# Attention in a two-layer encoder kernel: scores ahead of the wait for the exponential, bias sums ahead of a copy, filler products taken out

## The chip, the core and the metric

The kernel runs on one core of a Trainium2 chip. The core has a matrix engine (PE; its weight loads are listed as PEld), a vector engine (DVE), a scalar engine (ACT), a general engine (POOL) and a queue that issues transfers (SP). Each runs its own list of instructions in order, and they wait for one another through semaphores. The metric is the time of one execution on the device in microseconds.

## What is computed

A hybrid encoder trunk of two layers on 512 tokens and 16 meta tokens with 1024 channels. Layer 0 mixes tokens with an mLSTM and a retention, layer 1 with a neighbourhood attention; each layer ends in a mixture of 16 experts. The change lies in the attention of layer 1:

```
def odd_mixer(u, w_in, q_norm_g, k_norm_g, rpb, w_out):
    ...
    def row_block(r):
        ...
        s_band = jnp.einsum('bqhd,brkhd->bhqrk', q_row, k_band).astype(f32)
        ...
        s_band = jnp.where(col_in[:, None, :], s_band + bias, -jnp.inf)
        ...
        s_meta = jnp.einsum('bqhd,bkhd->bhqk', q_row, km).astype(f32)
        p = jax.nn.softmax(jnp.concatenate([s_meta, s_band], axis=-1), axis=-1).astype(v.dtype)
        v_flat = v_band.reshape(bsz, wr * GRID_W, NA_HEADS, NA_HEAD_DIM)
        return (jnp.einsum('bhqk,bkhd->bqhd', p[..., :N_META], vm)
                + jnp.einsum('bhqk,bkhd->bqhd', p[..., N_META:], v_flat))
```

There are 16 heads of 64 channels. Each token sees a window of the token grid and all meta tokens.

## The kernel before

The class `Attention` cuts the work into 8 groups (4 blocks of 128 tokens times 2 halves of the heads) of 4 pairs of heads, 32 pairs in all. Of each pair, every engine does one step:

- PE, `scores` (L1967): for both heads the product of 128 queries with 256 keys, into banks 0 and 1 for even pairs, 2 and 3 for odd ones.
- DVE, `scores` (L1843, L1847): adds the bias, writes the sum to one of three buffers `P` and takes the row's extreme; `neg` counts pairs that are through. Every two pairs take a new bias tile that a transfer brings (`load_bias`, L1764); `bias_in` tells of its landing. The first two tiles are loaded early by ACT, the others by SP, the third one behind eight small transfers (L1803).
- ACT, `weights` (L1775): the exponential of both heads with its row sums; `exp` counts pairs.
- PE, four transposes of `P` (L2016) into bank 4 or 5; `turned` counts pairs.
- DVE for even pairs (L1886), ACT for odd ones (L1791): copies the turned weights to one of two buffers `PT`; `copied` and `copied_act` count them.
- PE, `values` (L1989): four products of turned weights and values. For the first pair of a group it is preceded by a product with zeros over the whole bank (L1982).

Once per group the meta tokens are served: `meta_scores` (L1959) on PE, their maxima (L1829, L1830) and shift (L1855) on DVE, their exponential `meta_weights` (L1781) on ACT, a transpose (`turn_meta`, L1995), a copy (L1877), and `meta_values` (L2001), 512 columns wide. At the end of a group DVE sums up (L1861 to L1863) and scales the result (L1867).

The order on each engine is written out by hand in a loop over pairs `p`. On PE it was: wait for the copy of pair p-2, a filler, wait for the exponential of p, transposes of p, scores of p+2, values of p-1. The filler (L2013) multiplies weights that lie in the ring into the bank that the transposes then overwrite; nobody reads it. On DVE it was: copy of pair p if even, sums of pair p+2, and then what a group needs. DVE's sums of pair q wait for the transposes of q-3, since they share a buffer. Two wide products (`warm`, L143) stand ahead of the loop in either kernel.

Of the kernel before, what the change touches and what calls it, by code (L numbers as in the profile page):

```python
# [55 lines left out]
def trunk(nc, a, out, upto=99, dbg=None):  # L56

    ctx = ExitStack()
    with ctx:
# [18 lines left out]
        ident = sb("ident", [128, 128])  # L78
        gcol = sb("gcol", [128, 6, KB])
        bank = [ctx.enter_context(nc.psum_tensor(f"bank{i}", [128, 512], F32)) for i in range(8)]  # L80
# [45 lines left out]
        def high(x):  # L126

            if x.tensor.name != "ring":  # L130
                return bass.AP(rounded[x.tensor.name], x.offset, x.ap)
            slot, offset = divmod(x.offset, KB * BLK)
            return bass.AP(ring_rounded[slot], offset, [(KB * BLK, 128)] + list(x.ap[1:]))
# [120 lines left out]
        halves = [Halves(i) for i in range(2)]  # L254
# [1447 lines left out]
        class Attention:  # L1702
# [64 lines left out]
            def act(self, act, step):  # L1767
                def weights(q):
                    g, _, j, _ = self.pair(q)
                    if j == 0 and g >= 2:  # L1770
                        act.wait_ge(self.comb, g - 1)
                    act.wait_ge(self.neg, q + 1)
                    for i in range(2):
                        x = self.P[q % 3][:, self.W * i:self.W * i + self.W]
                        ins = act.activation(x, x, ACT.Exp, bias=self.mn[:, g % 2, j + i:j + i + 1], scale=-1.0,  # L1775
                                             accum_out=self.sum[:, g % 2, j + i:j + i + 1])
                    ins.then_inc(self.exp, 1)

                def meta_weights(g):
                    act.wait_ge(self.sub, g + 1)  # L1780
                    act.activation(self.Pm[g % 2], self.Pm[g % 2], ACT.Exp).then_inc(self.meta_exp, 1)  # L1781

                weights(0)
                for p in range(self.PAIRS):
                    if p + 1 < self.PAIRS:
                        weights(p + 1)
                    if p % 2:
                        act.wait_ge(self.turned, p + 1)
                        if p >= 2:
                            act.wait_ge(self.pv, p - 1)  # L1790
                        act.activation(self.PT[p % 2], bank[4 + p % 2][:, :], ACT.Copy).then_inc(self.copied_act, 1)  # L1791
                    if p % 4 == 3:
                        meta_weights(p // 4)

            def load(self, sp):
                sp.wait_ge(self.prep, 2)
# [25 lines left out]
            def dve(self, dve, step):  # L1822
                def by_head(x):

                    return x.rearrange("p (h k) -> p h k", h=8)

                def meta_maxima(g):
                    dve.wait_ge(self.s_meta, g + 1)
                    step(dve.tensor_copy(self.Sm[g % 2], bank[0][:, self.W:self.W + 8 * NM]))  # L1829
                    step(dve.tensor_reduce(self.mx[:, g % 2], by_head(self.Sm[g % 2]), AX.X, ALU.max))  # L1830

                def scores(q):
                    g, _, j, _ = self.pair(q)
                    dve.wait_ge(self.product, 2 * q + 2)
                    if j == 0:
                        meta_maxima(g)
                    c = q // 2
                    dve.wait_ge(self.bias_in[c % 2], 16 * (c // 2 + 1))
                    if q >= 3:
                        dve.wait_ge(self.turned, q - 2)  # L1840
                    for i in range(2):
                        w = slice(self.W * i, self.W * i + self.W)
                        ins = dve.tensor_tensor_reduce(self.P[q % 3][:, w], bank[2 * (q % 2) + i][:, 0:self.W],  # L1843
                                                       self.bias_at(c)[:, 2 * (q % 2) + i], -1.0, 3e38, ALU.add, ALU.min,
                                                       self.mn_grid[:, q % 2, i:i + 1])
                    step(ins)
                    dve.scalar_tensor_tensor(self.mn[:, g % 2, j:j + 2], self.mx[:, g % 2, j:j + 2], -1.0, self.mn_grid[:, q % 2],  # L1847
                                             ALU.mult, ALU.min).then_inc(self.neg, 1)

                def meta_shift(g):  # L1850

                    if g >= 2:
                        dve.wait_ge(self.p_turned, g - 1)
                    dve.wait_ge(self.neg, 4 * g + 4)
                    dve.tensor_tensor(by_head(self.Pm[g % 2]), by_head(self.Sm[g % 2]),  # L1855
                                      self.mn[:, g % 2].unsqueeze(2).broadcast_to([128, 8, NM]), ALU.add).then_inc(self.sub, 1)

                def sums(g):
                    dve.wait_ge(self.exp, 4 * g + 4)
                    dve.wait_ge(self.meta_exp, g + 1)  # L1860
                    step(dve.tensor_reduce(self.sum_meta, by_head(self.Pm[g % 2]), AX.X, ALU.add))  # L1861
                    step(dve.tensor_tensor(self.total, self.sum[:, g % 2], self.sum_meta, ALU.add))
                    step(dve.reciprocal(self.rinv, self.total))  # L1863

                def scale(g):
                    dve.wait_ge(self.o_meta, g + 1)
                    dve.tensor_tensor(self.place(g).rearrange("p (h e) -> p h e", h=8),  # L1867
                                      bank[6 + g % 2][:, :].rearrange("p (h e) -> p h e", h=8),
                                      self.rinv.unsqueeze(2).broadcast_to([128, 8, AD]), ALU.mult).then_inc(self.comb, 1)

                def take_meta_weights(g):
                    dve.wait_ge(self.p_turned, g + 1)
                    if g + 1 < self.GROUPS:
                        dve.wait_ge(self.product, 8 * g + 14)
                    if g:
                        dve.wait_ge(self.o_meta, g)
                    dve.tensor_copy(self.PmT, bank[1][:, self.W:self.W + 128]).then_inc(self.p_taken, 1)  # L1877

                scores(0)
                scores(1)  # L1880
                for p in range(self.PAIRS):
                    if p % 2 == 0:
                        dve.wait_ge(self.turned, p + 1)
                        if p >= 2:
                            dve.wait_ge(self.pv, p - 1)
                        dve.tensor_copy(self.PT[p % 2], bank[4 + p % 2][:, :]).then_inc(self.copied, 1)  # L1886
                    if p % 4 == 0 and p:
                        take_meta_weights(p // 4 - 1)
                    if p + 2 < self.PAIRS:
                        scores(p + 2)  # L1890
                    if p % 4 == 2:
                        meta_shift(p // 4)
                    if p % 4 == 0 and p:
                        sums(p // 4 - 1)
                    if p % 4 == 2 and p > 2:
                        scale(p // 4 - 1)
                take_meta_weights(self.GROUPS - 1)
                sums(self.GROUPS - 1)
                scale(self.GROUPS - 1)
# [52 lines left out]
            def pe(self, pe):  # L1952
# [18 lines left out]
                def copied(q):  # L1971

                    pe.wait_ge(self.copied_act if q % 2 else self.copied, q // 2 + 1)
# [33 lines left out]
                    scores(q)  # L2007
                warm(pe, 7, 2)
                for p in range(self.PAIRS):
                    if p >= 2:  # L2010
                        copied(p - 2)
                    w = halves[1].weights(6)[0](0)
                    pe.matmul(bank[4 + p % 2][:, :], high(w[:, 0:128]), high(w), start=True, stop=True)  # L2013
                    pe.wait_ge(self.exp, p + 1)
                    for m in range(4):
                        ins = pe.transpose(bank[4 + p % 2][:, 128 * m:128 * m + 128], self.P[p % 3][:, 128 * m:128 * m + 128],  # L2016
                                           ident[:, :])
                    ins.then_inc(self.turned, 1)
                    if p % 4 == 0 and p:
                        turn_meta(p // 4 - 1)  # L2020
                    if p + 2 < self.PAIRS:
                        if (p + 2) % 4 == 0:
                            meta_scores((p + 2) // 4)
                        scores(p + 2)
                    if p:
                        values(p - 1)
                    if p % 4 == 1 and p > 1:
                        meta_values(p // 4 - 1)
# [285 lines left out]
```

## Time and profile before

| | us |
|---|---|
| median of three runs | 2119.13 |
| lowest and highest of them | 2118.44, 2125.38 |
| the profiled execution | 2119.82 |
| its span, first to last instruction | 2117.7 |
| attention, first to last filler (L2013) | 1336.9 to 1428.7 |
| PE busy, whole span | 1940.7 |
| DVE busy, whole span | 1423.6 |
| ACT busy, whole span | 1070.7 |

The page gives busy times over the whole span. For a change in one stage one reads the windows (busy time of each engine and the granted clock of PE in one stretch), the timeline (instructions of one engine in order of time, equal ones merged, with the idle time ahead and what ended it in brackets), and from the differences of starts what each step takes on an engine that is never idle. The granted clock is 1.00 at 2.4 GHz and 0.50 at 1.2 GHz.

### The profile page before, as it was taken

How to read it: one execution, taken by the hardware profiler on the slowest of the kernel's cores; microseconds unless marked ns; L12 is line 12 of the kernel's file. 1: busy time of each engine (PE TensorE's matmuls, PEld its weight loads, DVE VectorE, ACT ScalarE, POOL GpSimd, SP SyncE). 2: the span in 40 equal slices, each digit the busy share in tenths (PEclk: the TensorE clock that was granted, in tenths of full speed). 3: DMA queues.
4: the chain of work that ended last, by engine and by line, in shares of the span. 5: the costliest groups of instructions: out<-in, count | busy, mean ns of one | idle time of the engine just before them, and what ended most of it. 6: DMA issues, size and time to landing. Idle time of an engine off the chain costs nothing. (4 is left out here: it accounts for less than half of the span.)

```text
span 2117.7 us, 24191 instructions
## 1 busy us (share of the span) xinstructions
PE 1940.7 (92%) x9150; PEld 1264.7 (60%) x9150; DVE 1423.6 (67%) x1482; ACT 1070.7 (51%) x957; POOL 507.1 (24%) x198
## 2 busy tenths in 40 slices
PE   6999999779399999999994999998759999999998
PEld 3777755457266666666663777675636666666664
DVE  4736245542789888898983553453479898988886
ACT  3350222311377777777753122341057777777774
POOL 1000000010124243333402220000014453636351
PEclk9999976878699999999996999999779999999999
DMA  5221220014399999999964212342549999999993
GB/s 173 80 78 42 83 80 13 1 41 163 144 367 380 389 382 388 379 384 385 387 258 145 79 41 80 102 149 81 201 149 371 382 384 387 383 386 379 389 378 143
DMA packets 151811, 487.37 MB, mean 230 GB/s; under 512 B 17060, under 2 KB 25764, under 8 KB 151752
## 3 DMA queue, kind: packets, MB, share of 16 engines
q1 hardware_dynamic: 137168, 452.13, 56.4%
q0 software_dynamic: 7168, 17.32, 3.7%
q10 hardware_dynamic: 7416, 17.12, 2.2%
q8 instruction: 39, 0.64, 0.1%
q14 instruction: 20, 0.16, 0.0%
HBM read 467.56 MB, written 17.30 MB: 229 GB/s over the span
## 5 line engine op out<-in xcount | busy, mean ns | idle before, releaser
L627 DVE TENSOR_TENSOR ring_r<-ring,arena_r 128x4096 fp32r<-128x4096 f32 x192 | 841.2, 4420 | 13.2 <-ACT arena_r L622 12.8
L545 PE MATMUL bank<-arena_r 128*66 128x512 f32 x3072 | 759.1, 394 | 1.7 <-DVE arena_r L641 1.7
L622 ACT ACTIVATE arena_r<-ring 128x4096 fp32r<-128x4096 f32 x192 | 692.5, 3624 | 54.2 <-PE bank L545 27.1
L545 PEld LDWEIGHTS bank<-arena_r 128*66 128x66 f32 x3072 | 418.2, 137 | 286.2 <-issue 3.5
L545 PE MATMUL bank<-ring_r,arena_r 128*66 128x512 f32 x1536 | 396.9, 394 | 0.0
L545 PEld LDWEIGHTS bank<-ring_r,arena_r 128*66 128x66 f32 x1536 | 204.9, 137 | 132.3 <-DVE ring_r L627 0.4
L152 PE MATMUL bank<-ring_r 128*128 128x512 f32 x896 | 216.9, 393 | 0.0
L152 PEld LDWEIGHTS bank<-ring_r 128*128 128x128 f32 x896 | 166.0, 188 | 35.4
L743 POOL DMA_INDIRECT out_h<-arena,small x16 | 88.0, 5497 | 290.8 <-ACT arena L665 290.8
L731 POOL DMA_INDIRECT arena<-h_normed,small x32 | 130.2, 4068 | 28.7 <-POOL small L728 27.7
L152 PE MATMUL bank<-ring_r,arena_r 128*128 128x512 f32 (+1 forms) x488 | 119.9, 406 | 17.4 <-DVEq L123 11.7
L235 DVE TENSOR_TENSOR ring_r<-ring,ring_r 128x4096 fp32r<-128x4096 f32 x18 | 79.6, 4423 | 71.5 <-ACT ring_r L230 70.9
L152 PE MATMUL bank<-ring_r,uT_r 128*128 128x512 f32 (+1 forms) x496 | 125.2, 394 | 0.0
L728 POOL COPY small<-small 66x1 uint32 (+1 forms) x32 | 98.6, 3083 | 91.6 <-DVEq L123 81.2
L152 PEld LDWEIGHTS bank<-ring_r,arena_r 128*128 128x128 f32 (+1 forms) x488 | 82.3, 170 | 51.5 <-DVEq L123 12.1
L743 POOL DMA_INDIRECT h_mid<-arena,small x16 | 24.1, 1509 | 355.1 <-ACT arena L665 355.1
L1112 POOL TENSOR_TENSOR small<-small 16x1 f32<-16x1 f32 (+1 forms) x16 | 12.2, 773 | 400.0 <-DVE small L1104 400.0
L706 DVE TENSOR_TENSOR arena_r<-bank,arena_r 128x264 fp32r<-128x264 f32 x64 | 27.7, 433 | 112.6 <-ACT arena_r L653 112.6
L739 POOL COPY small<-small 66x1 uint32 (+1 forms) x32 | 100.1, 3127 | 13.5 <-DMA h_mid<-arena,small 7.1
L152 PEld LDWEIGHTS bank<-ring_r,uT_r 128*128 128x128 f32 (+1 forms) x496 | 82.8, 167 | 32.1
L648 ACT ACTIVATE arena<-bank 66x512 f32<-66x512 f32 x64 | 34.5, 590 | 120.4 <-PE bank L545 120.4
L230 ACT ACTIVATE ring_r<-ring 128x4096 fp32r<-128x4096 f32 x18 | 65.1, 3616 | 37.5 <-PEq L248 25.9
(274 smaller groups left out, 1716.3 us busy)
## 6 DMA issues: line engine op xcount, KB each, us to landing
ring<-in_expert_w_gate SPq DMA_DIRECT2D x64, 2048.0 KB, 10.9
ring<-in_expert_w_up SPq DMA_DIRECT2D x64, 2048.0 KB, 11.4
ring<-in_expert_w_down SPq DMA_DIRECT2D x64, 2048.0 KB, 10.2
ring<-in_even_w_in SPq DMA_DIRECT2D x8, 2048.0 KB, 9.3
ring<-in_odd_w_in SPq DMA_DIRECT2D x6, 2048.0 KB, 8.6
uT<-in_rpb_tiles SPq DMA_DIRECT2D x14, 512.0 KB, 3.8
ring<-in_even_w_out SPq DMA_DIRECT2D x2, 2048.0 KB, 8.4
arena<-h_mid ACTq DMA_DIRECT2D x8, 512.0 KB, 5.4
```

The lines of the kernel that those rows point to most:

```text
L152: ins = pe.matmul(ps, high(still[a_](k)), high(moving[b_](k)), start=start and first, stop=stop and last)
L230: act.activation(high(ring[:, h]), ring[:, s], ACT.Copy).then_inc(self.hi, 1)
L235: eng.tensor_tensor(high(ring[:, s]), ring[:, s], part(ring[:, h]), ALU.subtract).then_inc(self.lo, 1)
L545: ins = pe.matmul(bank[banks[half]][0:CAP, :], high(lhs[a_](4 * rows + k)), high(w(k)), start=(rows == 0 and (a_, b_, k) == (0, 0, 0)), st ...
L622: act.activation(high(self.wh[self.HIGH_OF[j]]), ring[:, s], ACT.Copy).then_inc(self.w_hi, 1)
L627: dve.tensor_tensor(high(ring[:, s]), ring[:, s], part(self.wh[self.HIGH_OF[j]]), ALU.subtract).then_inc(self.w_lo, 1)
L648: act.activation(self.sg[:, half * BLK:half * BLK + BLK], bank[2 * half][0:CAP, :], ACT.Silu).then_inc(self.silu, 1)
L706: dve.tensor_tensor(high(self.hTl[:, 4 * half:4 * half + 4]), bank[6][:, 0:4 * CAP].rearrange("p (k c) -> p k c", k=4), part(self.hTh[:, 4 ...
L728: pool.tensor_copy(self.idxg, self.idx[:, bass.ds(e, 1)]).then_inc(self.idx_g, 1)
L731: pool.indirect_dma_start(out=self.xs, out_offset=None, in_=self.normed, in_offset=bass.IndirectOffsetOnAxis(ap=self.idxg, axis=0)).then_i ...
L739: pool.tensor_copy(self.idxs, self.idx[:, bass.ds(e, 1)]).then_inc(self.idx_s, 1)
L743: pool.indirect_dma_start(out=self.resid, out_offset=bass.IndirectOffsetOnAxis(ap=self.idxs, axis=0), in_=self.y_sb, in_offset=None, compu ...
```

## The change

On PE the filler goes, and the scores of pair p+2 (with `turn_meta` and `meta_scores` ahead of them where they fall due) move ahead of the wait for the exponential of pair p and its transposes; a wait for the sums of pair p on DVE comes ahead of them, which frees the banks that they write. On DVE the copy of turned weights moves behind the sums of pair p+2, and the meta shift comes one pair earlier. On ACT the meta exponential comes one pair earlier, ahead of the copy.

```
@@ -1784,13 +1784,13 @@
                 for p in range(self.PAIRS):
                     if p + 1 < self.PAIRS:
                         weights(p + 1)
+                    if p % 4 == 2:
+                        meta_weights(p // 4)
                     if p % 2:
                         act.wait_ge(self.turned, p + 1)
                         if p >= 2:
                             act.wait_ge(self.pv, p - 1)
                         act.activation(self.PT[p % 2], bank[4 + p % 2][:, :], ACT.Copy).then_inc(self.copied_act, 1)
-                    if p % 4 == 3:
-                        meta_weights(p // 4)
@@ -1879,17 +1879,17 @@
                 for p in range(self.PAIRS):
+                    if p % 4 == 0 and p:
+                        take_meta_weights(p // 4 - 1)
+                    if p + 2 < self.PAIRS:
+                        scores(p + 2)
+                    if p % 4 == 1:
+                        meta_shift(p // 4)
                     if p % 2 == 0:
                         dve.wait_ge(self.turned, p + 1)
                         if p >= 2:
                             dve.wait_ge(self.pv, p - 1)
                         dve.tensor_copy(self.PT[p % 2], bank[4 + p % 2][:, :]).then_inc(self.copied, 1)
-                    if p % 4 == 0 and p:
-                        take_meta_weights(p // 4 - 1)
-                    if p + 2 < self.PAIRS:
-                        scores(p + 2)
-                    if p % 4 == 2:
-                        meta_shift(p // 4)
                     if p % 4 == 0 and p:
                         sums(p // 4 - 1)
@@ -2007,21 +2007,21 @@
                 for p in range(self.PAIRS):
-                    if p >= 2:
-                        copied(p - 2)
-                    w = halves[1].weights(6)[0](0)
-                    pe.matmul(bank[4 + p % 2][:, :], high(w[:, 0:128]), high(w), start=True, stop=True)
-                    pe.wait_ge(self.exp, p + 1)
-                    for m in range(4):
-                        ins = pe.transpose(bank[4 + p % 2][:, 128 * m:128 * m + 128], self.P[p % 3][:, 128 * m:128 * m + 128],
-                                           ident[:, :])
-                    ins.then_inc(self.turned, 1)
+                    if p + 2 < self.PAIRS or p % 4 == 0:
+                        pe.wait_ge(self.neg, p + 1)
                     if p % 4 == 0 and p:
                         turn_meta(p // 4 - 1)
                     if p + 2 < self.PAIRS:
                         if (p + 2) % 4 == 0:
                             meta_scores((p + 2) // 4)
                         scores(p + 2)
+                    if p >= 2:
+                        copied(p - 2)
+                    pe.wait_ge(self.exp, p + 1)
+                    for m in range(4):
+                        ins = pe.transpose(bank[4 + p % 2][:, 128 * m:128 * m + 128], self.P[p % 3][:, 128 * m:128 * m + 128],
+                                           ident[:, :])
+                    ins.then_inc(self.turned, 1)
                     if p:
                         values(p - 1)
```

On PE at pairs 3 and 4 stood before (bank numbers tell the pairs; `at_copied` is the copy by DVE, `at_copied_act` that by ACT):

```order
L2013 MATMUL bank5<-ring3_r 128x512 [waits at_copied_act]
L2016 MATMUL bank5<-ident,ring 128x128 [waits at_exp]
L2016 MATMUL bank5<-ident,ring 128x128 x3
L1967 MATMUL bank2<-arena 128x256
L1967 MATMUL bank3<-arena 128x256
L1989 MATMUL bank6<-arena,ring 128x64 [waits at_copied]
L1989 MATMUL bank6<-arena,ring 128x64 x3
L2013 MATMUL bank4<-ring3_r 128x512 [waits at_copied]
L2016 MATMUL bank4<-ident,ring 128x128 [waits at_exp]
```

The same place on PE in the changed kernel, where the transposes are L2022:

```order
L1967 MATMUL bank2<-arena 128x256 [waits at_neg]
L1967 MATMUL bank3<-arena 128x256
L2022 MATMUL bank5<-ident,ring 128x128 [waits at_exp,at_copied_act]
L2022 MATMUL bank5<-ident,ring 128x128 x3
L1989 MATMUL bank6<-arena,ring 128x64 [waits at_copied]
L1989 MATMUL bank6<-arena,ring 128x64 x3
L1995 MATMUL bank1<-ident,uT 128x128 [waits at_meta_exp,at_neg]
L1967 MATMUL bank0<-arena 128x256
```

The scores of pair 5 (banks 2 and 3) moved ahead of the transposes of pair 3 (bank 5), and no filler is left.

On DVE at pair 2, from its copy to the sums of pair 4, stood before (the bias tile of pair 4 is in `uT`, and `at_bias_in0` tells of its landing):

```order
L1886 COPY ring<-bank4 128x512 [waits at_pv,at_turned]
L1829 COPY uT<-bank0 128x128 [waits at_s_meta,at_product]
L1830 TENSOR_REDUCE small<-uT 128x8 [waits dve_step]
L1843 ISA ring,small<-bank0,uT 128x256 [waits at_turned,at_bias_in0,dve_step]
L1843 ISA small 128x1
```

The same place on DVE in the changed kernel, where the copy is L1892:

```order
L1829 COPY uT<-bank0 128x128 [waits at_s_meta,at_product]
L1830 TENSOR_REDUCE small<-uT 128x8 [waits dve_step]
L1843 ISA ring,small<-bank0,uT 128x256 [waits at_turned,at_bias_in0,dve_step]
L1843 ISA small 128x1
L1843 ISA ring,small<-bank1,uT 128x256
L1843 ISA small 128x1
L1847 SCALAR_TENSOR_TENSOR small<-small 128x2 [waits dve_step]
L1892 COPY ring<-bank4 128x512 [waits at_pv,at_turned]
```

The copy of pair 2 now stands behind the wait for the bias tile of pair 4.

## Rows read from the trace of the kernel before

**Rows 1.** Page, part 1: busy time, share of the span, instructions of each engine.

```profile
PE 1940.7 (92%) x9150; PEld 1264.7 (60%) x9150; DVE 1423.6 (67%) x1482; ACT 1070.7 (51%) x957; POOL 507.1 (24%) x198
```

**Rows 2.** Windows: stretch, length; PE, PEld, DVE, ACT, POOL busy; clock; DMA share; GB/s.

```profile
1369.00:1381.00 12.00, 11.98 (x81) 8.86 (x81) 7.26 (x30) 5.42 (x19) 0.00 (x0) 1.00 0.33 89
```

**Rows 3.** Timeline of PE in one steady group: start, length, line, operation, shape.

```profile
1369.80 0.48 PE L2013 MATMUL bank<-ring_r 128*128 128x512 f32 x1
1370.12 0.60 PE L2016 MATMUL bank<-ident,ring 128*128 128x128 f32 x4
1370.64 0.70 PE L1967 MATMUL bank<-arena 64*128 64x256 f32 x4
1371.28 1.10 PE L1989 MATMUL bank<-arena,ring 128*128 128x64 f32 x8
1372.19 0.47 PE L2013 MATMUL bank<-ring_r 128*128 128x512 f32 x1
1372.64 0.66 PE L2016 MATMUL bank<-ident,ring 128*128 128x128 f32 x4
1373.32 0.33 PE L1995 MATMUL bank<-ident,uT 128*128 128x128 f32 x1
1373.58 0.70 PE L1967 MATMUL bank<-arena 64*128 64x256 f32 x4
...
1381.83 0.48 PE L2013 MATMUL bank<-ring_r 128*128 128x512 f32 x1
```

**Rows 4.** Timeline of DVE at pair 2; brackets: idle before, and what ended it.

```profile
1342.80 0.69 DVE L1886 COPY ring<-bank 128x512 f32<-128x512 f32 x1 [1.00 <-PE bank L2016]
...
1346.46 0.42 DVE L1843 CUSTOM_DVE_ANT_0 ring<-bank,uT 128x256 f32<-128x256 f32 x1 [1.56 <-DMA uT<-in_rpb_tiles]
...
1347.35 0.28 DVE L1855 TENSOR_TENSOR uT<-uT,small 128x128 f32<-128x128 f32 x1
```

**Rows 5.** Timeline of SP's issues ahead of that.

```profile
1336.82 5.41 SPq L1803 DMA_DIRECT2D arena<-arena  x8
1342.67 6.24 SPq L1764 DMA_DIRECT2D uT<-in_rpb_tiles  x3
```

**Rows 6.** Timeline of PE at pairs 3 and 4.

```profile
1346.53 1.10 PE L1989 MATMUL bank<-arena,ring 128*128 128x64 f32 x8
...
1348.61 0.65 PE L2016 MATMUL bank<-ident,ring 128*128 128x128 f32 x4 [0.69 <-ACT ring L1775]
...
1351.10 0.48 PE L2013 MATMUL bank<-ring_r 128*128 128x512 f32 x1
```

**Rows 7.** Timeline of PE where it resumes after standing still at full clock.

```profile
421.03 0.46 PE L1398 MATMUL bank<-arena 16*128 16x128 f32 x2 [1.25 <-DVE arena L1466]
...
1332.24 1.05 PE L1959 MATMUL bank<-small,arena 128*128 128x32 f32 x8 [1.54 <-POOLq L123]
...
1433.47 4.49 PE L1499 MATMUL bank<-ident,arena 16*128 16x16 f32 x40 [0.90 <-DVEq L123]
```

**Rows 8.** Windows in other stages, columns as in rows 2.

```profile
284.00:288.00 4.00, 4.00 (x14) 3.21 (x14) 2.27 (x5) 1.30 (x5) 0.00 (x0) 0.50 0.00 0
300.00:304.00 4.00, 4.00 (x27) 3.15 (x27) 1.75 (x5) 0.00 (x0) 0.00 (x0) 1.00 0.02 4
424.00:428.00 4.00, 4.00 (x16) 3.33 (x15) 0.00 (x0) 0.00 (x0) 0.00 (x0) 0.50 0.00 0
440.00:444.00 4.00, 4.00 (x23) 4.00 (x22) 3.02 (x5) 1.44 (x2) 0.89 (x1) 0.55 0.00 0
444.00:448.00 4.00, 1.02 (x10) 0.78 (x8) 4.00 (x6) 2.79 (x3) 3.80 (x2) 1.00 0.00 0
...
1335.00:1336.00 1.00, 1.00 (x2) 0.34 (x1) 0.96 (x8) 0.23 (x1) 0.00 (x0) 0.50 0.95 250
```

**Rows 9.** Timeline of PE where the clock rose.

```profile
292.68 5.74 PE L1172 MATMUL bank<-arena 128*128 128x512 f32 x8
...
438.22 6.80 PE L1499 MATMUL bank<-ident,arena 16*128 16x16 f32 x40 [7.38 <-DVEq L123]
```

## Prediction

> **What bounds the kernel now.** The page comes first: PE is busy for 92% of the span [rows 1], so the attention of the second layer, some 100 of 2118 us, can only give what it holds itself. Its busy time by stretches comes next: in 12 us of the steady part PE is busy for 11.98 at a granted clock of 1.00, DVE for 7.26 and ACT for 5.42 [rows 2]. Whether PE does needed work there, the order of PE's instructions in time tells [rows 3]. A group is four pairs of heads, and it lasts from the filler at 1369.80 to the one at 1381.83, 12.03 us. Each pair holds a filler (L2013), the four transposes (L2016), the scores of the pair after next (L1967) and the values of the pair before (L1989). From one start to the next, a filler takes 0.32 us, transposes 0.52, scores 0.64, values 0.91. Twice in the group PE also waits: the filler at 1372.19 is 0.45 us ahead of its transposes instead of 0.32, so the exponential came 0.13 late, and the transposes at 1372.64 are 0.68 ahead of L1995 instead of 0.52, another 0.16 for the meta tokens' exponential. So PE bounds the steady part, and the fillers are a tenth of it.
>
> The first pairs are different. DVE's score of pair 4 waits for its bias tile, which lands so late that the instruction starts at 1346.46 after 1.56 us of waiting [rows 4]. SP issues that tile at 1342.67, behind eight small transfers that take it from 1336.82 on [rows 5]. Nothing in the change touches this: the instant 1346.46 stays.
>
> **The change, part by part.** *Fillers gone, scores and waits in another order on PE.* Per steady group four fillers of 0.32 and the two waits of 0.13 and 0.16 go: 1.57 us, so a group takes 10.46. The waits go because the scores of pair p+2 (0.64) now stand ahead of the transposes that need the exponential of pair p, and the meta exponential is sent one pair earlier on ACT. The price of the new wait of PE for the bias sums of pair p is nothing in the steady part: those were made two pairs earlier, some 4 us. The 0.13 could survive, since the first exponential of a group still waits for the scaling of an earlier group on DVE; that is 0 to 0.9 us for seven groups, and I take 0. DVE (7.26) and ACT (5.42) keep their work and have room in 10.46 us. Pairs 4 to 31 are seven groups: 7 x 1.57 = 11.0 us.
>
> *Bias sums ahead of the copy on DVE.* In the steady part the copy comes some 0.9 us later and is needed a whole pair later, so it costs nothing. At pair 2 it is different. Before, DVE copied the turned weights of pair 2 at 1342.80, ahead of its wait for the bias tile [rows 4]. Now the copy stands behind that wait. The sum of pair 4 starts at 1346.46 and holds DVE until 1347.35, the copy then takes 0.69 [rows 4]: the copy is done at 1348.05. PE needs it for the values of pair 2. PE used to start these at 1346.53 [rows 6]; without four fillers of 0.32 it is there at about 1345.3. So PE, which before stood still for only 0.69 us at 1348.6 for an exponential [rows 6], now stands for about 2.7 us, between 2.3 and 3.1. By itself this costs little: values of pair 2 from 1348.1, then 0.26 for the turned meta weights (1373.32 to 1373.58 [rows 3]), 0.64 for scores, 0.52 for transposes and 0.91 for values brings PE to 1351.35; the kernel before had this much done at 1351.10 [rows 6]. So it loses 0.3 us here. With an undisturbed clock the sum is 11.0 - 0.3 = 10.7 us less.
>
> *The clock in that stall.* Here I expect most of the gain to go. Where PE stood still at full clock for 1.25 and 1.54 us (ahead of 421.03 and 1332.24 [rows 7]), the granted clock was 0.50 soon after: in 424 to 428 and in 1335 to 1336 [rows 8]. After 0.90 us, ahead of 1433.47, PE went on through its transposes undisturbed [rows 7], and after the 0.69 above too. A stall of 2.7 us lies on the side of the falls. What the lower of the two levels (1.2 instead of 2.4 GHz) costs, two stretches of the same lines L1203 and L1199 tell: 27 products in 4 us at 1.00, 14 at 0.50, with PE busy all the time [rows 8], a ratio of 1.93. If the whole steady group is stretched by it, a group costs 10.46 x 0.93 = 9.7 us more; if the scores are not (four of 0.64), 7.3.
>
> How long it stays down decides. In 284 to 288 the clock was at 0.50 with PE busy for the whole time on 128-row products of 129 columns, and it rose after the 512-column products of L1172 that start at 292.68 [rows 8, 9]. Attention without fillers consists of such narrow products, but for one pair in four, where the zeroing product and the meta tokens' values are 512 columns wide (L1982, L2001), right behind scores and transposes. It also rose in 440 to 444, when PE ran transposes alone [rows 8, 9]. So each group has one place at which the clock may return, and I take it that it does at the first or second: one group and a bit, 11 us, is paid. Bounds: half a group (4 us) to all that is left (about 6.9 groups, 50 to 67 us).
>
> The Trainium skill, page "TensorE: Matmul & The Clock Gate", section "Part 4: PE-mode transpose", says that transposes do not count as PE work for the clock. By that rule a quarter of what is left on PE here would do nothing for the clock, and it would not return. The stretch 440 to 448, where it rose from 0.50 to 1.00 with nothing but transposes on PE, does not agree.
>
> **The sum.** The profiled execution took 2119.8 us, 0.7 above the median, so sums made against it stand for the median within that. 2119.8 - 10.7 + 11 = 2120 us.
>
> **The rivals.** *A: the clock holds.* Then the reorder gives its whole 10.7 us: 2109, from 2106 to 2113. For it: a stall that falls partly beside dense work, and 0.90 and 0.69 us of standing still did no harm. Against it: two gaps, both shorter than 2.7 us, that were each followed by a fall.
>
> *B, my forecast: it falls in the stall and comes back one or two groups later.* 2119.8 - 10.7 + 4 to 19: 2113 to 2129.
>
> *C: it falls and stays down for most of the attention.* This is the case on the slow side: its place is the stall at 1345 to 1348, its price 7.3 to 9.7 us a group, and beyond two groups it turns the change into a loss. Down to the end of attention it gives 2119.8 - 10.7 + 50 to 67 = 2159 to 2176, 2168 in the middle. For it: the stretch from 284 on, in which full-time narrow products did not bring the clock back, and the fillers, which were the one wide product of each pair and are gone. Against it: the wide products once per group. The skill's rule on transposes would lead here; the trace speaks against that rule, so it adds nothing to the chance.
>
> **How the numbers follow.** A 0.22, B 0.45, C 0.33. The predicted time is B's, 2120 us. B alone would reach from 2113 to 2129. For 8 in 10 the range takes in A down to 2109 and C up to its middle: 2109 to 2168; what is left out is the upper half of C (0.16) and the edge of A (0.04). About 0.3% (6.4 us) is what a measurement of this kernel can tell from no change, so "faster" begins below 2112.8 and "slower" above 2125.5. Faster: nearly all of A and the lowest edge of B, 0.23. Same: the greater part of B, 0.34. Slower: C and the upper part of B, 0.43.
>
> **What would show each step.** PE's rows in time: no L2013, and a steady group, from one L1982 to the next, of about 10.5 us at a clock of 1.00; if it is above 11.5 at 1.00, a wait that I put at nothing is there, and the releaser of the transposes or of the values names it. The stall: PE's values of pair 2 should wait for the DVE copy until about 1348.1; if the wait is under 1 us, the step on the order of DVE is wrong. The clock: the stretches behind 1348 at 0.50, for one to two groups. At 1.00 all the way the run should be near 2109 (A), at 0.50 to the end of attention near 2168 (C). If the time is changed outside of attention by more than 1 us, it has a cause that I did not see.

## The result, and the profile after

The changed kernel took 2112.64 us, the median of 20 runs (2108.45 to 2125.47), beside 2120.45 us for the kernel before in 20 runs (2114.92 to 2135.53). The ratio estimated from all these runs is 0.9972, with a 95% interval from 0.9958 to 0.9985 (the two medians alone would give 0.9963). So it is a little faster, by 0.28%, where the prediction said 2120 and no change. The 20 times lie in two bunches: 14 from 2108.45 to 2114.91, and 6 from 2120.40 to 2125.47, with nothing between. PE's granted clock, as a mean over each run, goes with them: 0.934 to 0.938 in the first bunch, 0.929 to 0.932 in the second. There is a trace for either bunch: the profiled execution of 2108.45, shown here, which is the fastest of the 20, and one of 2121.61 (experiment 2).

| us, from the traces | before | after |
|---|---|---|
| attention, first L1959 to first L1499 behind it | 1332.24 to 1433.47: 101.23 | 1326.46 to 1420.95: 94.50 |
| up to the first L1982 | 8.45 | 7.87 |
| groups, from L1982 to L1982 | 11.89, 12.01 to 12.02 six times | 15.65, 11.16, 10.31 five times |
| from the last L1982 | 8.80 | 8.27 |
| the span less attention | 2016.4 | 2011.8 |

The last row is code that the change does not touch. In the traces of the experiments it lies between 2013.1 and 2016.4, so it moves by a few us from one execution to the next, and attention is what has to be compared.

First the answer to [rows 1], from part 1 of the page of the kernel after (busy time, share, instructions of each engine): PE does less work, the others the same.

```profile
PE 1930.5 (92%) x9118; PEld 1259.6 (60%) x9118; DVE 1422.0 (68%) x1482; ACT 1071.4 (51%) x957; POOL 507.4 (24%) x198
```

The answer to [rows 3] is the timeline of PE in a steady group of the kernel after (start, length, line, operation, shape). The transposes are L2022 here.

```profile
1361.13 0.47 PE L1982 MATMUL bank<-uT_r 128*128 128x512 f32 x1
1361.44 1.00 PE L1989 MATMUL bank<-arena,ring 128*128 128x64 f32 x8
1362.28 1.08 PE L2001 MATMUL bank<-arena,uT 128*128 128x512 f32 x2
1363.19 0.97 PE L1959 MATMUL bank<-small,arena 128*128 128x32 f32 x8
1364.10 0.70 PE L1967 MATMUL bank<-arena 64*128 64x256 f32 x4
1364.73 0.66 PE L2022 MATMUL bank<-ident,ring 128*128 128x128 f32 x4
1365.22 1.00 PE L1989 MATMUL bank<-arena,ring 128*128 128x64 f32 x8
...
1371.44 0.48 PE L1982 MATMUL bank<-uT_r 128*128 128x512 f32 x1
```

From one L1982 to the next it is 10.31 us, and the window over just this stretch (columns as in [rows 2]) shows that PE waits for nothing in it: 10.31 busy of 10.31, at a clock of 1.00.

```profile
1361.13:1371.44 10.31, 10.31 (x79) 8.17 (x78) 7.10 (x31) 5.55 (x20) 0.00 (x0) 1.00 0.32 99
```

Then the start, which answers to [rows 4] and [rows 5]. The timelines of SP and of DVE in the kernel after: the bias tile of pair 4 is issued behind the eight transfers of L1803 as before, the sum of pair 4 waits for it, and the copy of pair 2 (L1892) now stands behind that.

```profile
1330.28 5.76 SPq L1803 DMA_DIRECT2D arena<-arena  x8
1336.49 6.87 SPq L1764 DMA_DIRECT2D uT<-in_rpb_tiles  x3
```

```profile
1340.51 0.42 DVE L1843 CUSTOM_DVE_ANT_0 ring<-bank,uT 128x256 f32<-128x256 f32 x1 [2.68 <-DMA uT<-in_rpb_tiles]
...
1341.40 0.69 DVE L1892 COPY ring<-bank 128x512 f32<-128x512 f32 x1
```

PE at the same place, in answer to [rows 6]: it stands 2.35 us ahead of the values of pair 2, released by that copy.

```profile
1339.13 0.66 PE L2022 MATMUL bank<-ident,ring 128*128 128x128 f32 x4
1342.14 1.97 PE L1989 MATMUL bank<-arena,ring 128*128 128x64 f32 x8 [2.35 <-DVE ring L1892]
1343.90 0.42 PE L1995 MATMUL bank<-ident,uT 128*128 128x128 f32 x1
1344.25 1.23 PE L1967 MATMUL bank<-arena 64*128 64x256 f32 x4
...
1349.98 0.78 PE L1982 MATMUL bank<-uT_r 128*128 128x512 f32 x1
...
1351.97 1.08 PE L2001 MATMUL bank<-arena,uT 128*128 128x512 f32 x2
```

The windows over it tell the clock. It fell while PE still stood (the trace's record of the granted clock has 0.50 from 1341.52), and PE went on at half speed: scores of 0.70 us for four records take 1.23. After 10.2 us it came back, at 1351.76: 1.8 us after the start of the L1982 above, and just ahead of the L2001.

```profile
1340.00:1344.00 4.00, 1.86 (x9) 1.86 (x9) 2.39 (x11) 2.49 (x9) 0.00 (x0) 0.69 0.29 100
1344.00:1348.00 4.00, 4.00 (x18) 3.06 (x17) 2.27 (x10) 1.19 (x5) 0.00 (x0) 0.50 0.44 137
1348.00:1352.00 4.00, 4.00 (x19) 3.20 (x18) 1.26 (x7) 1.64 (x6) 0.00 (x0) 0.53 0.09 14
1352.00:1356.00 4.00, 4.00 (x30) 3.08 (x30) 1.35 (x6) 0.13 (x1) 0.00 (x0) 1.00 0.36 124
```

### The profile page after: what moved, and what is told of

Its sections match the earlier page's. It is cut to its first block and busy times, and to the rows that moved or that the text cites. A ratio compares the mean times of both kernels' runs of the same rounds, so it can differ in the third digit from the quotient of the medians.

```text
span 2106.3 us, 24164 instructions
## 1 busy us (share of the span) xinstructions
PE 1930.5 (92%) x9118; PEld 1259.6 (60%) x9118; DVE 1422.0 (68%) x1482; ACT 1071.4 (51%) x957; POOL 507.4 (24%) x198
## 5 line engine op out<-in xcount | busy, mean ns | idle before, releaser
L627 DVE TENSOR_TENSOR ring_r<-ring,arena_r 128x4096 fp32r<-128x4096 f32 x192 | 841.2, 4420 | 14.6 <-ACT arena_r L622 14.2
```

The source lines that it names most:

```text
L627: dve.tensor_tensor(high(ring[:, s]), ring[:, s], part(self.wh[self.HIGH_OF[j]]), ALU.subtract).then_inc(self.w_lo, 1)
```

## The experiments

Line numbers in kernels with added lines are one or two higher than in the changed kernel; edits are against the changed kernel unless said otherwise. Ratios are to the kernel before, run beside each experiment. Where one execution is all there is, no ratio is given.

**1. The late bias tile.** SP issues the third tile ahead of the eight small transfers.

```
     def load(self, sp):
         sp.wait_ge(self.prep, 2)
+        self.load_bias(sp, 2)
         for h in range(AH):
             if h == 8:
-                for c in range(2, 5):
+                for c in range(3, 5):
```

> The changed kernel with one move: SP issues the bias tile of pair 4 ahead of the eight small transfers instead of behind them. Attention is measured from the first L1959 to the first L1499: 101.2 us before, 94.5 changed. Theory S (the stall of PE at pair 2 behind that tile, and nothing else, costs the clock): PE stands for less than 1 us at pair 2, the clock stays at 1.00 from the loop's start to its end, the first two groups take 10.3 like the others, attention about 88.3 us (94.5 less 5.3 and 0.9), run about 2106. Rival N (without fillers the narrow products cannot hold the clock whatever the waits are): a stretch at 0.50 again, attention above 92 us.

Measured: 2104.69 us (2102.81 to 2106.96), ratio 0.9912 [0.9889, 0.9935], lower than the median of either kernel; only experiment 8 has a lower one, and the two intervals overlap. Attention takes 87.44 us: 7.87, then groups of 9.45 and 10.31 six times, then 8.26. PE at pairs 3 to 5 (timeline):

```profile
1344.06 0.66 PE L2023 MATMUL bank<-ident,ring 128*128 128x128 f32 x4
1344.55 1.00 PE L1990 MATMUL bank<-arena,ring 128*128 128x64 f32 x8
1345.39 0.28 PE L1996 MATMUL bank<-ident,uT 128*128 128x128 f32 x1
```

No wait stands there, and the clock, which had fallen ahead of the loop, is at 1.00 from 1336.70 to the end of attention. So the stall comes from the late tile behind which the copy was put, and with its consequences it costs 94.50 - 87.44 = 7.1 us in the profiled execution.

**2. The changed kernel once more**, for the upper bunch of its times.

> The changed kernel once more, as it is, for a second trace of one execution. If the stall behind the late bias tile is fixed by the order, PE stands 2.3 to 2.4 us before the values of pair 2 again; the clock falls within 3 us of it, and only the length of the stretch at 0.50 (10 us in the first trace) differs: 10 us again (attention about 94.5) or about 20 (attention about 103 to 105, the upper cluster of its times, 2120 to 2125).

Measured: one execution, 2121.61 us. The same stall, of 2.40 us, and the same fall, but the windows show another end:

```profile
1346.80 1.97 PE L1989 MATMUL bank<-arena,ring 128*128 128x64 f32 x8 [2.40 <-DVE ring L1892]
```

```profile
1348.00:1352.00 4.00, 4.00 (x19) 3.13 (x18) 1.68 (x8) 1.27 (x7) 0.00 (x0) 0.50 0.55 136
...
1372.00:1376.00 4.00, 4.00 (x17) 3.25 (x18) 1.23 (x6) 1.77 (x6) 0.00 (x0) 0.50 0.13 16
1376.00:1380.00 4.00, 4.00 (x23) 2.78 (x23) 0.62 (x3) 0.00 (x0) 0.00 (x0) 0.82 0.35 115
```

The clock is at 0.50 for 30.7 us, from 1346.71 to 1377.43. It passes the first L1982 behind the stall (1354.63) and comes back 3.6 us after the second (1373.83). Groups are 15.70, 19.20, 12.04 and then 10.31; attention takes 104.33 us. The two traces of the same kernel differ in attention by 9.8 us, about the distance of the two bunches.

**3. The stall without the fall.** Three wide products, as the kernel has them ahead of the loop, in the stall.

```
                     ins.then_inc(self.turned, 1)
+                    if p == 3:
+                        warm(pe, 7, 3)
                     if p:
                         values(p - 1)
```

> The changed kernel with three wide products (the helper of L143, into bank 7, which nobody uses then) ahead of the values of pair 2, at the place of the stall; the stall of DVE and the order stay. Theory S: PE is busy instead of standing still, the clock stays at 1.00, and the price left is the time of the stall alone: attention about 90 to 91 us, run about 2109. Rival N: the clock falls behind it all the same, attention 94 us or more.

Measured: 2108.72 us (2106.59 to 2112.90), ratio 0.9937 [0.9913, 0.9960]. PE's timeline, and the window behind it:

```profile
1340.57 2.74 PE L143 MATMUL bank<-ident 128*128 128x512 f32 x6
1344.98 1.10 PE L1989 MATMUL bank<-arena,ring 128*128 128x64 f32 x8 [1.68 <-DVE ring L1892]
```

```profile
1344.00:1348.00 4.00, 3.02 (x25) 2.56 (x25) 2.72 (x15) 2.58 (x9) 0.00 (x0) 1.00 0.23 41
```

The products fill a part of the time for which PE waits, they shorten nothing, and the values start when the copy is there. But the clock is 1.00 throughout, and attention takes 90.40 us. The values of pair 2 are set by the tile, so the two traces are compared from there to the end of attention: 90.40 - 16.02 = 74.38 here, 94.50 - 15.68 = 78.82 in the kernel after, 104.33 - 15.75 = 88.58 in experiment 2. So 10.2 us at half clock cost 4.4 us, and 30.7 us cost 14.2.

**4. Wide products behind the stall** instead: the same two lines, put behind `values(p - 1)`.

> The changed kernel with three wide products (L143, bank 7) behind the values of pair 2, so behind the stall instead of in it; the tile stays late. If wide products are what brings the clock back, the stretch at 0.50 ends with them: 3 to 7 us instead of 10 to 31, and attention takes 94 to 97 us with their own time of 2.6 to 5.1. If they are not, 10 us or more at 0.50, attention 98 us or more.

Measured: one execution, 2110.74 us, attention 94.59. PE's timeline and windows:

```profile
1343.82 1.97 PE L1989 MATMUL bank<-arena,ring 128*128 128x64 f32 x8 [3.35 <-DVE ring L1892]
1345.58 4.43 PE L143 MATMUL bank<-ident 128*128 128x512 f32 x6
```

```profile
1344.00:1348.00 4.00, 4.00 (x11) 2.70 (x12) 0.61 (x5) 1.77 (x7) 0.00 (x0) 0.50 0.47 133
1348.00:1352.00 4.00, 4.00 (x21) 2.29 (x19) 1.07 (x7) 0.00 (x0) 0.00 (x0) 0.89 0.04 6
```

The stall is longer here (3.35 us), as the clock had not fallen ahead of the loop and PE came there earlier. The clock fell in it, at 1342.03, and was back at 1348.86, within the wide products: 6.8 us, the upper end of what was expected if they bring it back. They take 4.3 us, and from the values of pair 2 to the end it is 94.59 - 15.13 = 79.46 us, as in the kernel after (78.82) within a us.

**5. The parts of the change, each alone.** First the filler put back into the changed kernel, then (against the kernel before) the filler taken out alone.

```
                     if p >= 2:
                         copied(p - 2)
+                    w = halves[1].weights(6)[0](0)
+                    pe.matmul(bank[4 + p % 2][:, :], high(w[:, 0:128]), high(w), start=True, stop=True)
                     pe.wait_ge(self.exp, p + 1)
```

> The changed order with the fillers back, each ahead of the wait for the exponential. Theory S: four fillers of 0.32 a group come back and the waits stay away, so a steady group takes about 11.6 us (10.3 changed, 12.0 before); the stall at pair 2 shrinks by the fillers ahead of it to about 1.3 us, and if the clock holds attention takes about 98 us, run about 2117; with a fall about 102. Rival N: the clock stays at 1.00 because of the fillers. Rival O (the order, not the fillers, is what shortened the steady group): 10.3 to 10.8 us.

> The kernel before with nothing but its fillers taken out. If the gain is the fillers' own 0.32 a pair, a steady group takes about 10.7 us (the two waits of 0.13 and 0.16 stay). If the wait for the exponential takes their place, since it follows the scores by one pair less work of PE than in the changed order, about 11 to 12 us, with the releaser of the transposes ACT L1775. Theory S: here DVE copies pair 2 in time, but PE stands before the transposes of pair 4 for about 2 us, so the clock falls too. Attention 93 to 98 us, run 2112 to 2117.

Measured: 2119.24 us, ratio 0.9978 [0.9962, 0.9993], for the order with fillers; 2119.60 us, ratio 0.9994 [0.9972, 1.0016], for the fillers gone, whose times spread from 2110.65 to 2128.76. Neither lot of times is one bunch. Of the twelve runs with fillers six take 2112.35 to 2117.22 and six 2121.26 to 2122.21; the trace is of one of the latter (2121.40). With the fillers gone two take about 2110.7, five 2116.83 to 2119.75, five 2126.98 to 2128.76; the trace is of 2119.45. So the medians say little, and the parts are compared in the traces. Attention takes 102.78 and 101.53 us there, as long as before; for the second, 93 to 98 was expected. A steady group takes 11.43 and 11.49 us. So either alone gives 0.5 to 0.6 us a group, and both together 12.01 - 10.31 = 1.70: without the filler, the old order waits for the exponential, as PE's timeline with the fillers gone shows, first at pair 4 and then once in each steady group.

```profile
1347.73 0.93 PE L2014 MATMUL bank<-ident,ring 128*128 128x128 f32 x4 [2.56 <-ACT ring L1775]
...
1375.32 0.63 PE L2014 MATMUL bank<-ident,ring 128*128 128x128 f32 x4 [0.63 <-ACT ring L1775]
```

In both traces, the clock falls at the first pairs for 10.2 us. With the new order it does so although every pair has its wide filler (L2021); the stall in PE's timeline is 1.44 us, and the window behind it is at 0.50. Two more fillers pass at 0.50 before it comes back, at 1357.09. What the clock did in the six shorter runs no trace shows.

```profile
1344.42 0.50 PE L2021 MATMUL bank<-ring_r 128*128 128x512 f32 x1
1344.76 0.60 PE L2024 MATMUL bank<-ident,ring 128*128 128x128 f32 x4
1346.80 1.52 PE L1989 MATMUL bank<-arena,ring 128*128 128x64 f32 x6 [1.44 <-DVE ring L1892]
...
1350.04 0.79 PE L2021 MATMUL bank<-ring_r 128*128 128x512 f32 x1
...
1354.38 0.79 PE L2021 MATMUL bank<-ring_r 128*128 128x512 f32 x1
```

```profile
1347.00:1350.00 3.00, 3.00 (x13) 2.17 (x13) 0.58 (x5) 1.75 (x7) 0.00 (x0) 0.50 0.27 68
```

**6. DVE's part undone**: the copy ahead of the sums again. The meta shift stays where the change put it.

```
+                    if p % 2 == 0:
+                        dve.wait_ge(self.turned, p + 1)
...
                     if p % 4 == 0 and p:
                         take_meta_weights(p // 4 - 1)
                     if p + 2 < self.PAIRS:
                         scores(p + 2)
                     if p % 4 == 1:
                         meta_shift(p // 4)
-                    if p % 2 == 0:
-                        dve.wait_ge(self.turned, p + 1)
...
```

> The changed kernel with DVE's copy of turned weights put back ahead of the take of meta weights and the bias sums; PE and ACT as changed. If the copy behind the bias tile makes the stall, PE now does the values of pair 2 (0.91 us) ahead of it and stands 1.0 to 1.6 us, for the bias sums of pair 4, instead of 2.35; the clock falls in fewer executions. A steady group stays at 10.3 us, as the copy has a pair's time. Attention 89 to 94 us, run 2107 to 2112. Rival: the copy's place matters in the steady part (sums of a pair come 0.7 us later), group above 10.6 us and the run above the changed one.

Measured: 2113.06 us (2106.43 to 2120.39), ratio 0.9964 [0.9952, 0.9976], which cannot be told from the changed kernel's 0.9972. The trace is of the slowest of the eight runs: attention takes 104.14 us in it, with the clock at 0.50 for 27.3 us, from 1345.45 to 1372.75. PE's timeline shows why the stall did not go, and what a steady group has instead:

```profile
1344.09 0.33 PE L1995 MATMUL bank<-ident,uT 128*128 128x128 f32 x1 [2.32 <-DVE small L1847]
...
1400.86 0.63 PE L2022 MATMUL bank<-ident,ring 128*128 128x128 f32 x4 [0.48 <-ACT ring L1775]
```

PE passes the values of pair 2 and then waits 2.32 us for the sums of pair 4, which wait for the same tile. So the late tile makes a stall in either order of DVE; only its place differs. (In this trace the clock did not fall ahead of the loop, which brings PE there 1.6 us earlier.) And a steady group takes 10.85, not 10.31. With the copy ahead, the sums come later, and so does the scaling of an earlier group (L1867) behind them. ACT's exponential waits for that scaling, and the transposes wait 0.48 for the exponential. ACT's timeline has the same place:

```profile
1399.62 0.51 ACT L1775 ACTIVATE ring<-ring,small 128x256 f32<-128x256 f32 x1 [4.20 <-DVE arena L1867]
```

The order of DVE is worth 0.54 us a group.

**7. ACT's part undone**, on top of experiment 1, so that the late tile does not hide it: the meta exponential at `p % 4 == 3` again, behind the copy.

```
-                    if p % 4 == 2:
-                        meta_weights(p // 4)
                     if p % 2:
                         act.wait_ge(self.turned, p + 1)
...
+                    if p % 4 == 3:
+                        meta_weights(p // 4)
```

> The changed kernel with the early bias tile and ACT's meta exponential put back behind the copy, a pair later, as before. If that edit carried the 0.16 us a group that the prediction gave to it, a steady group takes 10.4 to 10.5 us; if PE's own move of the scores already covers it (PE asks for it a pair and a half later), 10.31 as without the edit.

Measured: one execution, 2134.62 us, attention 119.33. PE's timeline, and a window behind it:

```profile
1353.90 0.30 PE L1996 MATMUL bank<-ident,uT 128*128 128x128 f32 x1 [1.37 <-ACT uT L1781]
...
1365.75 0.30 PE L1996 MATMUL bank<-ident,uT 128*128 128x128 f32 x1 [1.37 <-ACT uT L1781]
1365.98 0.70 PE L1968 MATMUL bank<-arena 64*128 64x256 f32 x4
1366.61 1.12 PE L2023 MATMUL bank<-ident,ring 128*128 128x128 f32 x4
```

```profile
1367.00:1370.00 3.00, 3.00 (x16) 2.65 (x14) 2.12 (x10) 1.09 (x4) 0.00 (x0) 0.50 0.43 149
```

A group at full clock takes 11.85 us, 1.54 more than 10.31, of which 1.37 is the wait for the meta exponential; neither expectation allowed for that. The first of these waits left the clock alone; behind the second it fell, and it stayed down for 44.4 us, past two L1982. Groups of 19.20 and 19.21 follow. At full clock again, the same wait left it alone once more (1418.77) and took it once more (it fell at 1431.46). So in this execution the edit, of two lines on an engine with room, cost more than the rest of the change gains.

**8. The stand ahead of the loop.** [rows 7] had 1.54 us ahead of attention, a wait of PE for POOL's clearing. On top of experiment 1, that wait moves to the first product with zeros, which needs it.

```
+                    if q == 0:
+                        pe.wait_ge(self.clear, 1)
                     if j == 0:
                         pe.matmul(bank[6 + g % 2][:, :].rearrange("p (a c) -> p a c", a=4), high(self.zero),
...
                 pe.wait_ge(self.prep, 2)
-                pe.wait_ge(self.clear, 1)
                 meta_scores(0)
```

> The changed kernel with the early bias tile, and PE's wait for POOL's clearing moved from the start of attention to the first product with zeros, which is the first to read a cleared buffer. PE stood 1.54 us ahead of attention, 0.73 of it for POOL's two clears; now about 0.8. Theory (idle time ahead of narrow products is what pulls the clock down): at 0.8 us the clock holds at the start, L143 takes 1.7 us instead of 3.5, attention 87.4 - 1.7 = about 85.7 and the start 0.7 earlier, run about 2102 to 2103. Rival: the clock falls at the start all the same, run 2104.

Measured: 2103.85 us (2100.39 to 2107.60), ratio 0.9916 [0.9893, 0.9938], the same as experiment 1 within the intervals. The gap ahead of attention is 0.72 instead of 1.54, the clock does not fall there, and PE reaches the first L1982 after 6.34 instead of 7.87 us. But attention takes 88.18 us, not the 85.7 that this would give: PE now comes to the values before the copies are made.

```profile
1343.01 1.11 PE L1992 MATMUL bank<-arena,ring 128*128 128x64 f32 x8 [0.96 <-DVE ring L1893]
...
1348.53 0.66 PE L1992 MATMUL bank<-arena,ring 128*128 128x64 f32 x4 [0.78 <-DVE ring L1893]
```

**9. Two controls.** The early tile in the kernel before (the edit of experiment 1), and experiment 1 without the two wide products that either kernel has ahead of the loop (`- warm(pe, 7, 2)`).

> The kernel before with nothing but the early bias tile of pair 4. If the tile costs time only through the stall that the changed order builds on it, the gain here is what PE stands before the transposes of pair 4: 0.7 to 1.1 us, run 2119 to 2121, steady group 12.0. Rival: the tile's lateness costs the kernel before as much as the changed one, 5 to 7 us, run about 2114.

> The changed kernel with the early bias tile, and without the two wide products of L143 ahead of the loop. They take 3.5 us at a clock of 0.50 and 1.7 at 1.00. The idle 1.54 us ahead of attention can pull the clock to 0.50; what the loop itself does then shows whether it brings the clock back. Theory B (it does, behind the first wide product of a group): some 7 to 20 us at 0.50, costing 3 to 9, attention 87 to 94 us, run 2104 to 2111. Theory C (narrow products never bring it back): attention above 110 us, run above 2125. If the clock does not fall at the start, attention 84 to 86 us and run about 2102.

Measured: 2118.31 us, ratio 0.9993 [0.9983, 1.0002], and 2105.81 us, ratio 0.9949 [0.9930, 0.9967]. In the kernel before, the late tile costs 1.2 us of the first group (10.73 instead of 11.89 in the trace), which the runs cannot tell from nothing; its steady groups stay at 12.00 to 12.02. (Attention is 98.97 in that trace, 2.3 less than before, but 1.1 of this is a clock that did not fall ahead of the loop.) Without the wide products the clock fell at 1332.88 and was back at 1339.71, 1.5 us after the first L1982 (at 1338.20); attention took 87.94, half a us more than in experiment 1. Two of the six runs took 2111.80 and 2114.88, above all runs of experiment 1; no trace shows why.

## Why the prediction came out as it did

**The work of PE.** A steady group was put at 10.46 us and measures 10.31, without a wait; that the new wait for the bias sums costs nothing there was right. Without a fall of the clock, attention was put at 101.23 - 10.7 = 90.5 us, and experiment 3 has 90.40. In part this is luck. The seven groups of 1.57 us begin with pair 4, but the comparison that gave the 0.3 (up to 1351.10) has already passed that pair's step. From pair 5 on the prediction's own terms are 27 fillers and six times both waits, 10.4 us, and its sum 10.1. That a group saved 1.70 instead of 1.57 made up for it: beyond fillers and waits, the transposes take 0.49 us from start to start in the new order and took 0.52 in the old one.

**The stall.** It stands where the prediction put it, ahead of the values of pair 2 and released by DVE's copy. From the start of the sum to that of the copy 0.89 us were taken and 0.89 measured. It lasts 2.35 us instead of 2.7, inside the range of 2.3 to 3.1. The early tile takes it away, so its cause is shown.

**The fall of the clock** came in both traces of the changed kernel, as forecast, and in the loop without the stall (experiments 1, 8 and 9) it did not come. With the stall filled (experiment 3) it did not come either. But the rows that the forecast went by are weaker than it took them for. The gap of 1.25 us [rows 7] is in all 13 traces, and the clock fell behind it in seven; in that of the kernel after it was still 1.00 nine us later:

```profile
420.61 0.45 PE L1398 MATMUL bank<-arena 16*128 16x128 f32 x2 [1.25 <-DVE arena L1466]
```

The 0.90 us that "did no harm" was followed by a fall within 1.1 us in four of the 13. What bears the forecast out is the longer stalls: after those of 2.32, 2.35, 2.40, 2.56 and 3.35 us (experiments 2, 4, 5, 6 and the kernel after) it fell each time.

**The step that failed is the price of the cold stretch.** The prediction let the clock come back at the first or the second L1982 behind the stall and paid one price for both, "one group and a bit", 11 us, with half a group (4 us) as the lower bound. Both returns were seen, the first in the profiled execution and the second in experiment 2, but 11 us is the price of neither: the comparison behind experiment 3 gives 4.4 and 14.2. The price of a cold us was not at fault: 9.7 us a group of 10.46 + 9.7 makes 0.48 us for each us at 0.50, and the two stretches give 0.43 and 0.46. The length was. The stall stands ahead of the values of pair 2, and the next L1982 comes with the values of pair 4, half a group later, at 1349.98 after 1342.14. A return there is 8 us of cold work and the little until the clock has risen, not a group and more. If the bunches are the two traces, 14 of 20 runs came back there and 6 a group later, and the median lies in the cheaper bunch. With the prediction's own lower bound the sum would have been 2119.8 - 10.7 + 4 = 2113.

**The rivals.** The clock did not hold in either trace (A), though most of the lower bunch lies within A's 2106 to 2113: the time alone would not have told A from B. It did not stay down for most of attention (C): the longer stretch was 30.7 us, and no run was above 2125.5. What stood for C, the narrow products from 284 us on that did not bring the clock back, has no L1982 in it. (The share of transposes in what is left on PE, put at a quarter there, is nearer a fifth by the prediction's own terms, 2.3 of 10.46 us.)

**What was priced at the wrong place.** The copy behind the sums was said to cost nothing in the steady part. It does more: it gains 0.54 us a group (experiment 6). The meta exponential was given the 0.16 us that PE waited for it before; in the new order, in which its transpose stands ahead of the scores, leaving it where it was costs 1.54 us a group and the clock besides (experiment 7). The group came out near its sum because both were in the change.

**Outside attention** the prediction called more than 1 us a cause that it did not see. The traces of all the kernels, with the same code there, differ by up to 4.6 us (2011.8 to 2016.4), so that bound was too narrow for one execution against another.

**What stays open.** Why some executions come back at the first L1982 and others at the second was not settled: the products around both are the same. Nor is it shown that wide products are what brings the clock back. For it: in the loop's eight returns, in seven traces, it rose 1.4 to 5.7 us after an L1982, and in experiment 4 within wide products put there. Against it: in the kernel after it rose ahead of L2001, and in the order with fillers (experiment 5) two wide fillers passed at 0.50. That each of the 20 runs belongs to one of the two traces is an inference from the times and the mean clock: 20.5 us more at 0.50 in 2110 make it 0.005 lower, and the bunches average 0.936 and 0.930.

## What to carry to other kernels

When a stall may take the clock, find the places in the program at which it may come back, count from the stall to each, and price them one by one; here the first made 4 us and the second 14, where one price of 11 was expected for both. Before work is taken out of the bounding engine, look at the first rounds of its loop for what arrives late: the early tile, on top of the change, made a gain of 0.3% into one of 0.9%. And an order that spans several engines is one step: the filler and the order gave 0.5 to 0.6 us a group each alone and 1.70 together, and without DVE's or ACT's move 0.54 or 1.54 of that was lost.

## What the hardware showed that was not expected

- A wide product in each pair did not hold the clock over a stall of 1.44 us (the trace of the order with fillers, experiment 5), while 1.68 us of waiting right behind three wide products did no harm (experiment 3).
- The same short wait may take the clock or leave it. It fell behind the 1.25 us of [rows 7] in 7 of 13 traces, behind the 1.54 us ahead of attention in 7 of the 12 that have it, behind the waits of 1.36 and 1.37 us in experiment 7 in 2 of 4 cases, and behind the 0.90 us at the end of attention in 4 of 13. Behind the five stalls of 2.3 us and more it fell every time.
- Transposes alone can bring the clock back, and hold it. In every one of the 13 traces it rose to 1.00 between 440 and 444 us, while PE ran nothing but transposes (L1499) after 7.4 us of standing still [rows 9]; in the kernel before it rose at 443.59, 5.4 us after they began. Behind attention they run alone once more, and the window of the kernel after shows 1.00:

```profile
1421.00:1424.00 3.00, 3.00 (x30) 2.97 (x31) 2.16 (x5) 0.74 (x2) 0.00 (x0) 1.00 0.02 5
```

  In the four traces in which it fell there (experiments 3, 4, 6 and 8), it was back 3.4 us later, still within the transposes. The rule that the prediction weighed, of the Trainium skill ("TensorE: Matmul & The Clock Gate", "Part 4: PE-mode transpose"), has them not count as work of PE in the same way; these rows, 440 to 448 in [rows 8] above all, do not agree.
- Idle time that is taken away ahead of a loop may come back in it: 1.53 us less before the first L1982 became waits of 0.96 and 0.78 us (experiment 8).
